# A hybrid decoder layer on 8 cores: four edits in the order and the waits of the MLP

### What does this kernel compute?

```python
h2 = _rmsnorm(x, norm2_g)                                     # x: (2048 + 16 rows per core, 1024)
x = x + (jnp.square(jax.nn.relu(h2 @ w_up)) @ w_down)         # w_up (1024, 4096), w_down (4096, 1024)
y = _rmsnorm(x, norm_f_g)
```

### What was edited?

Four edits, all in the MLP:

1. VectorE no longer waits for the stores of wkv_p ahead of its list. `H2T1` lies where stores of x1 may still read, so before the first copy to it (`("h2", 4)`) VectorE now waits for the stores of x1 (`d_xs1`).
2. ScalarE has its own order, `ACT_MORDER`: each `h2` that stands right behind an `up` goes two places forward, ahead of two Relus. This moves the eight woven copies.
3. The sample's up-projection is one piece per block, `("us", fb)`: the same 64 matmuls, in eight ranges of 16 columns of one bank, then one Relu (128x128) into a new buffer `rls` and one square (128x128). The occurrence numbers of the other up pieces are counted without the sample (`UP_AT`).
4. In block 0 the `h2` of tile 7 stands ahead of `("sdn", 0)`.

```diff
-        H2Ts = M.alloc("H2Ts", [128, 8, NS], BF16); actTs = M.alloc("actTs", [128, 8, NS], BF16); accS = M.alloc("accS", [128, 8, NS], F32)
+        H2Ts = M.alloc("H2Ts", [128, 8, NS], BF16); actTs = M.alloc("actTs", [128, 8, NS], BF16); accS = M.alloc("accS", [128, 8, NS], F32); rls = M.alloc("rls", [128, 8 * NS], BF16)
...
+        PE_US = steps("pe_us", ["p"]); ACT_US = steps("act_us", ["rl"]); DVE_US = steps("dve_us", ["sq"])
...
+        UP_AT = lambda fb, gi, fc: (fb * 4 + max(gi - 1, 0)) * 8 + fc
...
         for fb in range(NFB):
...
             if fb == 0:
-                MORDER += d[:1] + [("h2", NTILE)] + d[1:2] + ups(0, 1) + d[2:3] + h2(2)[:2] + d[3:] + h2(2)[2:3] + [("sdn", 0)] + h2(2)[3:]
+                MORDER += d[:1] + [("h2", NTILE)] + d[1:2] + [("us", 0)] + d[2:3] + h2(2)[:2] + d[3:] + h2(2)[2:] + [("sdn", 0)]
             else:
-                MORDER += ups(fb, 0) + d[:2] + ups(fb, 1) + d[2:] + [("sdn", fb)]
+                MORDER += ups(fb, 0) + d[:2] + [("us", fb)] + d[2:] + [("sdn", fb)]
...
+        ACT_MORDER = list(MORDER)
+        for j, p in enumerate(MORDER):
+            if p[0] == "h2" and MORDER[j - 1][0] == "up":
+                ACT_MORDER[j - 2:j + 1] = [p] + ACT_MORDER[j - 2:j]
...
         for fb in range(NFB - 1):
...
             if p[0] == "h2":
...
             elif p[0] == "up":
-                BM.fill(p, ACT_UP.at((p[1] * 5 + p[2]) * 8 + p[3], "rl"))
+                BM.fill(p, ACT_UP.at(UP_AT(*p[1:]), "rl"))
+            elif p[0] == "us":
+                BM.fill(p, ACT_US.at(p[1], "rl"))
             elif p[0] == "sdn":
...
             elif p[0] == "sx":
...
-                        rhs = H2T[t0 // 4][:, c, :] if npart == 128 else H2Ts[:, c, 0:NS]
-                        o = pe.matmul(pb[:, 0:ncols], lhsT=WUP[fb % 2][:, c, fc * 128:(fc + 1) * 128], rhs=rhs, start=(c == 0), stop=(c == 7))
+                        o = pe.matmul(pb[:, 0:ncols], lhsT=WUP[fb % 2][:, c, fc * 128:(fc + 1) * 128], rhs=H2T[t0 // 4][:, c, :], start=(c == 0), stop=(c == 7))
...
+                elif p[0] == "us":
...
+                    fb = p[1]
+                    if fb == 0:
+                        pe.wait_ge(*DVE_H2.at(H2_AT[NTILE], "h"))
+                    pb = PS[open_in(plan, p)]
+                    for fc in range(8):
+                        for c in range(8):
+                            o = pe.matmul(pb[:, fc * NS:(fc + 1) * NS], lhsT=WUP[fb % 2][:, c, fc * 128:(fc + 1) * 128], rhs=H2Ts[:, c, 0:NS], start=(c == 0), stop=(c == 7))
+                    o.then_inc(PE_US.sem, 1)
                 elif p[0] == "sdn":
...
-                            ready(d == 0, o, DVE_UP.at((fb * 5 + 1) * 8 + fc, "sq"))
+                            ready(d == 0 and fc == 0, o, DVE_US.at(fb, "sq"))
...
                 elif p[0] == "sx":
...
-                            ready(k == 0 and dh == 0, o, DVE_UP.at((fb * 5 + gi) * 8 + fc, "sq"))
+                            ready(k == 0 and dh == 0, o, DVE_UP.at(UP_AT(fb, gi, fc), "sq"))
...
             def convert_up(fb, k):
...
-                    dve.wait_ge(*PE_UP.at((fb - 1) * 40 - 1, "p"))
+                    dve.wait_ge(*PE_UP.at((fb - 1) * 32 - 1, "p"))
...
                 else:
...
-                    ncols, o = nt * npart, (fb * 5 + gi) * 8 + fc
-                    if gi == 1:
-                        dst = actTs[:, fc, :]
-                        if fb and fc == 0:
-                            dve.wait_ge(*PE_SDN.at(fb - 1, "p"))
-                    else:
-                        dst = actT[:, fc, :]
-                        if (fb or gi) and fc == 0:
-                            dve.wait_ge(*PE_DN.at((fb * NTILE + t0) * 2 - 1, "p"))
-                    dve.tensor_tensor(out=dst, in0=rl[o % 2][:, 0:ncols], in1=rl[o % 2][:, 0:ncols], op=ALU.mult)._wait_ge(*ACT_UP.at(o, "rl")).then_inc(DVE_UP.sem, 1)
+                    ncols, o = nt * npart, UP_AT(fb, gi, fc)
+                    if (fb or gi) and fc == 0:
+                        dve.wait_ge(*PE_DN.at((fb * NTILE + t0) * 2 - 1, "p"))
+                    dve.tensor_tensor(out=actT[:, fc, :], in0=rl[o % 2][:, 0:ncols], in1=rl[o % 2][:, 0:ncols], op=ALU.mult)._wait_ge(*ACT_UP.at(o, "rl")).then_inc(DVE_UP.sem, 1)
...
-            dve.wait_ge(*DVE_END.at(0, "rs")); dve.wait_ge(*d_wkvp.at(4)); dve.wait_ge(*d_pout.at(1)); dve.wait_ge(*d_shp.at(1))
+            dve.wait_ge(*DVE_END.at(0, "rs")); dve.wait_ge(*d_pout.at(1)); dve.wait_ge(*d_shp.at(1))
             for p in MORDER:
+                if p == ("h2", 4):
...
+                    dve.wait_ge(*d_xs1[0].at(NTILE // 2)); dve.wait_ge(*d_xs1[1].at(NTILE // 2))
...
+                elif p[0] == "us":
+                    if p[1]:
+                        dve.wait_ge(*PE_SDN.at(p[1] - 1, "p"))
+                    dve.tensor_tensor(out=actTs[:].rearrange("p f b -> p (f b)"), in0=rls[:, :], in1=rls[:, :], op=ALU.mult)._wait_ge(*ACT_US.at(p[1], "rl")).then_inc(DVE_US.sem, 1)
                 elif p[0] == "sdn":
...
                 else:
...
-                    ncols, o = nt * npart, (fb * 5 + gi) * 8 + fc
+                    ncols, o = nt * npart, UP_AT(fb, gi, fc)
...
-            for p in MORDER:
+            for p in ACT_MORDER:
...
+                elif p[0] == "us":
+                    if p[1]:
+                        act.wait_ge(*DVE_US.at(p[1] - 1, "sq"))
+                    act.activation(out=rls[:, :], in_=PS[BM.bank(p)][:, 0:8 * NS], func=AF.Relu)._wait_ge(*PE_US.at(p[1], "p")).then_inc(ACT_US.sem, 1)
                 elif p[0] == "sx":
...
```

### What does the profiler show before the change?

One profiled execution on the slowest core, in us unless ns is written; L12 is line 12 of the kernel. 1 busy time (PEld: TensorE's weight loads), 2 busy tenths in 40 slices (PEclk: granted clock), 3 DMA queues, 4 the chain that ended last, 5 costly groups with the idle time before them and its releaser, 6 DMA issues.

```text
span 1138.2 us, 28651 instructions; the slowest of 8 cores (1126.1 to 1138.2 us)
## 1 busy us (share of the span) xinstructions
PE 949.4 (83%) x11749; PEld 548.9 (48%) x11824; DVE 648.0 (57%) x1264; ACT 561.8 (49%) x1136; POOL 186.8 (16%) x247
## 2 busy tenths in 40 slices
PE   0276789788888889798667878799999999999996
PEld 0054556556565656565444344344444454444442
DVE  1345687979788896968664244434433443334544
ACT  3066878777786978877435331431231124113432
POOL 0022133535344442423110000000000000000000
PEclk9997889899898999999877989999999999999998
DMA  8811231021212121010455631322240223001121
GB/s 246 289 42 44 86 113 59 26 90 39 95 58 94 58 76 50 24 41 22 132 187 181 213 112 56 128 94 75 78 145 1 74 59 128 1 1 75 72 79 74
DMA packets 30107, 99.94 MB, mean 88 GB/s; under 512 B 5356, under 2 KB 6282, under 8 KB 28938
## 3 DMA queue, kind: packets, MB, share of 16 engines
q1 hardware_dynamic: 29978, 98.11, 26.3%
HBM read 78.71 MB, written 19.85 MB: 87 GB/s over the span
## 4 chain that ended last, share of the span: by engine, by line
PE 60%; DVE 12%; ACT 11%; issue 8%; DMA 7%; SPq 1%; POOL 1%; ACTq 0%; DVEq 0%; POOLq 0%
PE ps L907 20%; PE ps L933 18%; PE ps L1044 6%; DMA stgw<-w_in 3%; PE ps L1216 3%; PE ps L1006 2%; DMA stgm<-w_up 2%; PE ps L1058 1%; ACT TMP L1579 1%; DVE UB L1356 1%; PE ps L1121 1%; PE ps L1114 1%; DVE QB L1361 1%; DMA wkv_p<-BHR 1%; ACT LW L1618 1%
## 5 line engine op out<-in xcount | busy, mean ns | idle before, releaser
L907 PE MATMUL ps<-H2T,WUP 128*128 128x512 bf16 x1002 | 234.7, 393 | 3.9 <-DVE H2T L1269 2.6
L933 PE MATMUL ps<-WDN,actT 128*128 128x512 bf16 x1001 | 225.7, 383 | 3.1 <-ACT rl L1547 1.9
L1547 ACT ACTIVATE rl<-ps 128x512 bf16<-128x512 f32 (+1 forms) x160 | 80.5, 514 | 294.6 <-PE ps L907 288.6
L907 PEld LDWEIGHTS ps<-H2T,WUP 128*128 128x128 bf16 x1024 | 102.3, 101 | 130.1 <-issue 35.3
L933 PEld LDWEIGHTS ps<-WDN,actT 128*128 128x128 bf16 x1024 | 100.5, 99 | 122.9 <-issue 5.0
L1514 DVE SCALAR_TENSOR_TENSOR X<-ps,rs,X 128x512 f32<-128x512 f32 x128 | 94.6, 748 | 104.9 <-PE ps L933 93.7
L1282 DVE TENSOR_TENSOR actT<-rl 128x512 bf16<-128x512 bf16 x128 | 54.1, 425 | 155.0 <-ACT rl L1547 154.9
L1044 PE MATMUL ps<-hT,WIN 128*128 128x257 bf16 x896 | 125.7, 291 | 5.6 <-DVE VBF L1316 2.2
L1044 PEld LDWEIGHTS ps<-hT,WIN 128*128 128x128 bf16 x896 | 87.6, 104 | 28.4 <-DVE VBF L1316 3.8
L1579 ACT ACTIVATE TMP<-ps,pder 128x256 f32<-128x256 f32 x112 | 53.3, 477 | 41.6 <-PE ps L1044 41.2
L1361 DVE TENSOR_TENSOR QB<-ps,QB 128x512 bf16<-128x512 f32 x80 | 54.7, 683 | 7.5 <-PE ps L1133 7.2
(11 more groups left out here) (263 smaller groups left out, 1686.6 us busy)
## 6 DMA issues: line engine op xcount, KB each, us to landing
stgm<-w_up SPq DMA_DIRECT2D x32, 512.0 KB, 3.8
stgm<-w_down SPq DMA_DIRECT2D x32, 512.0 KB, 3.9
stgw<-w_in SPq DMA_DIRECT2D x8, 1152.0 KB, 14.4
xin<-x SPq DMA_DIRECT2D x16, 512.0 KB, 6.0
xo<-x SPq DMA_DIRECT2D x16, 512.0 KB, 4.1
x<-xo SPq DMA_DIRECT2D x16, 512.0 KB, 2.8
X<-x SPq DMA_DIRECT2D x16, 512.0 KB, 6.3
y<-X SPq DMA_DIRECT2D x16, 512.0 KB, 2.7
```

The costliest lines, as they stand in the source:

```text
L907: o = pe.matmul(pb[:, 0:ncols], lhsT=WUP[fb % 2][:, c, fc * 128:(fc + 1) * 128], rhs=rhs, start=(c == 0), stop=(c == 7))
L933: o = pe.matmul(pb[:, :], lhsT=actT[:, fc, k * 128:(k + 1) * 128], rhs=WDN[fb % 2][:, fc, dh * 512:(dh + 1) * 512], start=(fc == 0), stop= ...
L1547: act.activation(out=rl[o % 2][:, 0:ncols], in_=PS[plan.bank(p)][:, 0:ncols], func=AF.Relu)._wait_ge(*PE_UP.at(o, "p")).then_inc(ACT_UP.se ...
```

### How fast was the old version?

| | us |
|---|---|
| median of 3 runs | 1133.04 |
| lowest, highest | 1129.57, 1155.95 |
| the profiled execution | 1139.71 |
| its span (core 6, the slowest) | 1138.2 |
| spans of the eight cores | 1126.1 to 1138.2 |
| busy on core 6: TensorE, VectorE, ScalarE, GpSimd | 949.4 (83%), 648.0 (57%), 561.8 (49%), 186.8 (16%) |

### What was expected?

MLP was taken as TensorE work in a row, bounded by its stalls and slow stretches. 8.2 + 2.7 + 14.5 + 3.6 = 29.0 us, less 1.8 given back and 1.5 chance, from 1133.0: 1107 us, range 1098 to 1118.

### Did it help?

Faster: a run takes 2.5% less time than it did.

The changed kernel takes 1103.76 us in the median of 4 runs, the kernel before, run beside it, 1132.3 us. The ratio is 0.9747 (95%: 0.9701 to 0.9793), about 28.6 us less. Both kernels have an execution now and then in which a whole die is slowed (1182.84 us and 1155.95 us here); the ratios leave such runs out, the medians don't (without them they are 1101.57 us and 1131.57 us). The forecast was 1107 us.

What follows compares the result with a forecast made beforehand.

Steps and rivals of the forecast that it cites:

- what is given back: MLP, 650 to 740 us: about 60 us of work becomes dense and is granted 3% less clock, costing 1.8 us.
- the last rival: Whole MLP: clock stays at 0.81, so 384 us of TensorE work takes 76 us more, 1183 us; chance 0.03.
- Step 1: Block 0 start: without VectorE's wait for the state's stores, TensorE's wait for H2Ts and slow restart go; 8.2 us.
- The new wait for x1's stores: VectorE, first copy to H2T1: the added wait was put at nothing, with bounds of 0 to 1 us.
- Step 2: Block 0: fourth transposes ahead of the sample's down-projection hide VectorE's copy; 2.7 us, or 1.2 without the slow start.
- the certain half: Block 0, transposes made last: 1.69 us where 0.445 would do, 1.24 us lost, apart from the chance slow start.
- Step 3: Block 0 weave: ScalarE's eight copies two pieces sooner, transposes 3.90 us apart in place of 5.71; 14.5 us.
- Step 4: Block 3: the sample's up-projection in one bank removes a bank stall and slow matmuls after it; 3.6 us.
- No other transfer took the store's place: Block 0, 650 to 655 us: another transfer holds the engines and the 8.2 us gain vanishes, 1115 us; chance 0.09.
- The weights do come late: Block 0: next block's w_up late, VectorE waits up to 3 us; if banks don't hide it, 1110 us; chance 0.10.
- a sign of being wrong: MLP: the prediction is wrong if VectorE or ScalarE waits for an x1 or w_up transfer.
- The clock didn't stay at 0.81: MLP: clock stays at 0.81 through the 60 us that become dense, 14 us in place of 1.8, 1119 us; chance 0.06.

Runs made afterwards that it cites:

- the part 1 run above: Kernel before with only VectorE's wait for the state's stores exchanged for the later one for x1's stores: 1120.61 us, ratio 0.9894.
- the run above: Changed kernel with two extra 512 KB loads ahead of the next block's first weight load, coming about 8 us later: 1104.67 us, ratio 0.9761.
- before once more: Kernel before, unchanged, profiled once more for its clock: 1130.9 us.
- part 1 undone: Changed kernel with VectorE's wait for the state's stores put back: 1112.43 us, ratio 0.9837 to the kernel before.
- part 2 undone: Changed kernel with block 0's fourth transposes behind the sample's down-projection again: 1105.0 us, ratio 0.9756 to the kernel before.

### Why the prediction came out as it did

The time was forecast at 1107 and is 1103.76 us. Each part was found where it was said to be, but one step of the sum failed, and several sizes were off; the 3 us between forecast and result are less than the noise and say nothing for or against the steps.

**The step that failed: what is given back.** The prediction took 1.8 us off because "a denser TensorE is granted less", from a mean clock of 0.97 between 740 and 1130. TensorE became denser, and the clock was granted in full: 1.00 in both windows of every core of after, with TensorE busy for 340 to 345 of 345 us in the second. The kernel before, profiled again, also shows 1.00 from 740 to 1085 in all cores, at a density that hadn't changed. So the 0.97 belonged to that one execution, and there to one die, die 1, whose cores show 0.97 to 0.98. No price of density shows in any of the eleven later profiles. The 0.97 would also account for core 6: 3% of 390 us is 11.7 us (with block 3's slow start in it, which the sum has too), and with the 29.0 of the sum that makes up to 40.7 of the 41.7 us by which its span fell. Without the give-back, the prediction's own sum gives 1105.5 us. What makes the clock fall to 0.81 in single executions, no run here shows.

The rule cited in the prediction isn't borne out either. By the Trainium skill (TensorE: Matmul & The Clock Gate, Seeing it yourself) dense matmuls on three cores of a die or more bring 13/16 of the clock for as long as they last. In these eleven profiles eight cores ran them for 345 us at 1.00, and in the first one die held 0.97 to 0.98. The measurement decides, and the last rival didn't come about in them.

**Step 1, 8.2 us.** Measured 10.2 us undone and 12.0 us alone. The mechanism is as stated: the wait of VectorE, the copy behind it, the wait of TensorE (6.90 us before, 6.98 in the run with the wait back), and the half clock. The size was read in core 6, one of the cheapest; by core the price is 7.3 to 12.7 us in the first profile and 8.1 to 10.2 in the second, so the term was too small by 2 to 4 us, as the prediction's low end allowed. Which die gains more changes from profile to profile: the cores of die 0 waited longer in the first (9.0 to 10.8 us against 6.2 to 7.6), those of die 1 in the second (7.6 to 8.7 against 6.1 to 7.9). The new wait for x1's stores costs nothing in any row.

**Step 2, 2.7 us.** Measured 1.0 us undone, which is the price of the certain half; the slow start came in one core of eight there. It came in two and in four cores of eight in the profiles of before, so taking it off the forecast whole was a choice and not a finding.

Steps 1 and 2 can be read together in core 6: from the first down-projection of block 0 to the up-projection of tiles 4 to 7 it was 29.21 us (641.61 to 670.82) and is 19.44 (638.41 to 657.85), 9.8 us less. The terms gave 6.90 + 0.25 + 1.01 + 1.24 = 9.4. The rest is ahead of the wait: 0.2 us in the first 16 matmuls, at a clock of 0.87 from 640 to 644, and 0.2 in the second 16.

One reading runs through several terms. The prediction priced the sample's 64 matmuls at 1.83 us, from core 6. The group behind them has 31 matmuls on record where 32 ran, so its first one is missing from the trace and the start is 0.21 us late. Core 5 of the same profile has all 32:

```profile
789.35 1.76 PE L907 MATMUL ps<-H2Ts,WUP 128*128 128x16 bf16 x64
790.97 7.07 PE L933 MATMUL ps<-WDN,actT 128*128 128x512 bf16 x32
```

That is 1.62 us, with eight banks as in the part 1 run above (650.16 to 651.78) and with one bank in the changed kernel. For the same reason step 1's slow restart is 1.47 us in core 6 where the prediction has 0.25 + 1.01, and step 2's certain half is 1.0 where it has 1.24 (the 5.08 us of the earlier trace rows are for 15 matmuls). The two errors cancel in the sum.

**Step 3, 14.5 us.** Measured 13.0 us undone and 15.9 alone, with 14.5 between them. The rhythm is 3.90 us, as worked out. The second place brings 0.08 us of it.

**Step 4, 3.6 us.** Measured 2.5 us undone; the rows of that run give 3.6 in its slowest core. With the floor at 1.62 us the prediction's own rows give 2.37 + 1.45 = 3.8. It took the slow start behind the stall (1.45 us) as certain, and that is chance here as in step 2: it is absent in cores 3 and 7 of its own profile, where the price is 2.2 us. Blocks 1 and 2 gain nothing, as it said: the sample's matmuls take 1.62 us there in both kernels. The new Relu takes 0.26 to 0.28 us, between its bounds of 0.17 and 0.60.

**The rivals.** No other transfer took the store's place. The weights do come late in one core: VectorE waits 2.4 us for w_up in core 6, which the prediction had named as a sign of being wrong, but TensorE doesn't stand for it, and up to 7.5 us would be hidden; made later than that, they cost what the run above shows. The clock didn't stay at 0.81, nor near the 0.97 that was expected from 650 us on.

Undone one at a time, the four parts add up to 13.0 + 10.2 + 2.5 + 1.0 = 26.7 us of the 28.6. The 1.9 us between are less than the interval of the ratio (0.0092, 10 us) and stay open.

### What carries over to other kernels?

A queue that is in order makes a small copy wait for everything ahead of it. Put the copy that feeds TensorE ahead of the last eviction in its engine's queue; a single place is enough as long as it ends before it is wanted, and the gain is the wait times its count.

A wait placed at the head of an engine's stage, for a transfer whose data only a later instruction needs, is worth what stands behind it, and that is read on the other engine (6.9 us of 11.2 here), with the one to two and a half microseconds that the half clock after it costs.

A mean clock under 1 in one profile isn't a property of the kernel. Look at the other die and at a second profile before a loss is worked out from it.

Before a price is read as a distance between two groups, look at the count of the second. Where one matmul is missing (31 for 32), the distance is too long by that matmul; another core often has the full count.

### What did the runs show of the hardware?

- The mean granted clock of a dense MLP on eight cores was 1.00 from 740 to 1085 us in every core of eleven profiles. The episodes at 0.81 after 740 us stood in one profile of before, in one die.
- A stall of 7 us brought the 1.2 GHz level (0.50 from 656 to 660, 0.53 to 664), and every stall of 4.8 to 10.9 us at this place in before, before once more and part 1 undone had a slow restart behind it that cost 0.9 to 2.6 us. After 0.9 to 1.1 us of waiting a fall came in 7 cores of 24 (part 2 undone and the two profiles of before) and cost about 1.7 us.
- 64 matmuls with 16 columns take 1.62 us, in one bank as in eight.
- VectorE could fall 7.5 us behind on a conversion before TensorE, with eight banks in hand, stood for it; waits up to 6.8 us cost it nothing.
